# Two mixers of a one-core transformer: order of softmax scaling, weight splits and root steps on VectorE, and a place for four normed tiles

**Trace summary.** How to read it: one execution, slowest core, us unless ns; L and a number is a source line. 1 busy time by engine, 2 the same in 40 slices (tenths; PEclk the granted TensorE clock), 3 DMA queues, 4 the chain that set the end, 5 groups by cost and what they waited for, 6 DMA issues and landing times.

```text
span 4178.0 us, 51795 instructions
## 1 busy us (share of the span) xinstructions
PE 3935.1 (94%) x20450; PEld 3296.5 (79%) x20450; DVE 2536.0 (61%) x4082; ACT 1393.8 (33%) x1981; POOL 526.3 (13%) x529
## 2 busy tenths in 40 slices
PE   8999998899999999988999898889999989999998
PEld 6888875788878878667887678778888877887886
DVE  4666655664575566457743569857666466876335
ACT  2222323322242223233222238822211234863223
POOL 1000300300030012003001400032000051103001
PEclk8999998999999998899999999999999999999999
DMA  4454210243434432113432101112333102322221
GB/s 194 180 203 150 84 51 31 104 174 136 150 142 148 154 121 72 51 51 117 153 124 72 66 12 31 54 67 91 130 113 121 61 26 75 70 71 80 92 95 67
DMA packets 71230, 415.99 MB, mean 100 GB/s; under 512 B 8928, under 2 KB 12128, under 8 KB 30048
## 3 DMA queue, kind: packets, MB, share of 16 engines
q1 hardware_dynamic: 69744, 406.63, 27.6%
q10 hardware_dynamic: 1264, 6.29, 0.4%
HBM read 391.92 MB, written 2.10 MB: 94 GB/s over the span
## 4 chain that ended last, share of the span: by engine, by line
PE 78%; DVE 14%; ACT 3%; issue 3%; POOL 2%; DMA 1%; DVEq 0%; ACTq 0%; SPq 0%; POOLq 0%
PE ps L1788 23%; PE ps L1789 22%; PE ps L1790 22%; DVE w_lo L2542 2%; DVE nmax L3421 2%; PE ps L1782 1%; ACT w_hi L1183 1%; PE ps L2437 1%; POOL sq_h_lat L1007 1%; DVE gp_lo L3438 1%; DVE rstd_lat L2803 1%; DVE x_lat L2814 1%; DVE mp_lo L3438 1%; DVE x_lat L2825 1%; DVE gprob L3433 1%
## 5 line engine op out<-in xcount | busy, mean ns | idle before, releaser
L1788 PE MATMUL ps<-h_hi,w_lo 128*128 128x512 f32 (+1 forms) x2928 | 1129.3, 386 | 111.7 <-DVE h_lo L2833 65.1
L1790 PE MATMUL ps<-h_hi,w_hi 128*128 128x512 f32 (+1 forms) x2928 | 1101.3, 376 | 0.0
L1789 PE MATMUL ps<-h_lo,w_hi 128*128 128x512 f32 (+1 forms) x2856 | 1076.2, 377 | 0.0
L2542 DVE TENSOR_TENSOR w_lo<-raw,w_hi 128x2048 fp32r<-128x2048 f32 (+4 forms) x275 | 593.9, 2160 | 673.8 <-ACT w_hi L1183 673.0
L1183 ACT ACTIVATE w_hi<-raw 128x2048 fp32r<-128x2048 f32 (+4 forms) x275 | 482.5, 1755 | 1429.1 <-PE ps L1790 1245.1
L1788 PEld LDWEIGHTS ps<-h_hi,w_lo 128*128 128x128 f32 x2928 | 567.6, 194 | 228.6 <-DVE h_lo L2833 57.7
L1790 PEld LDWEIGHTS ps<-h_hi,w_hi 128*128 128x128 f32 x2928 | 567.0, 194 | 98.1
L1789 PEld LDWEIGHTS ps<-h_lo,w_hi 128*128 128x128 f32 x2856 | 554.4, 194 | 89.1 <-issue 1.0
L1788 PE MATMUL ps<-hid_hi,w_lo 128*128 128x512 f32 (+1 forms) x1272 | 501.2, 394 | 13.9 <-DVE w_lo L2542 6.6
L2560 DVE SCALAR_TENSOR_TENSOR ada_acc<-raw,c_act,ada_acc 128x256 f32<-128x256 f32 x1141 | 498.6, 481 | 16.8
L1790 PE MATMUL ps<-hid_hi,w_hi 128*128 128x512 f32 (+1 forms) x1272 | 491.8, 387 | 0.0
(11 more groups left out here) (457 smaller groups left out, 5922.7 us busy)
## 6 DMA issues: line engine op xcount, KB each, us to landing
raw<-ada SPq DMA_DIRECT2D x114, 1024.0 KB, 4.9
raw<-ffn_in SPq DMA_DIRECT2D x87, 1024.0 KB, 6.8
raw<-mlp_in SPq DMA_DIRECT2D x32, 1024.0 KB, 4.9
raw<-mlp_out SPq DMA_DIRECT2D x32, 1024.0 KB, 4.9
raw<-ffn_out SPq DMA_DIRECT2D x32, 768.0 KB, 4.5
raw<-ffn_out SPq DMA_DIRECT2D x32, 640.0 KB, 3.9
raw<-mix_p SPq DMA_DIRECT2D x14, 1024.0 KB, 4.9
raw<-mix_x SPq DMA_DIRECT2D x8, 1024.0 KB, 4.8
```

What stands on the lines that cost most here:

```text
L1788: eng.matmul(out, lo_w, hi_x, start=first, stop=False, skip_group_check=True)
L1789: eng.matmul(out, hi_w, lo_x, start=False, stop=False, skip_group_check=True)
L1790: return eng.matmul(out, hi_w, hi_x, start=False, stop=last, skip_group_check=True)
L2542: eng.tensor_tensor(w_lo[:, slot, 0:ln.width], raw[:, slot, 0:ln.width], w_hi[:, slot, 0:ln.width].bitcast(F32), ALU.subtract).then_inc(s_ ...
```

**Old kernel.**

| | before |
|---|---|
| median of 3 runs | 4169.49 us |
| the profiled execution: time, span | 4179.7 us, 4178.0 us |
| TensorE busy (matmul) | 3935.1 us, 94% |
| VectorE busy | 2536.0 us, 61% |
| ScalarE busy | 1393.8 us, 33% |
| GpSimd busy | 526.3 us, 13% |
| mean granted TensorE clock | 0.963 |
| chain that ended last | PE 78%, DVE 14%, ACT 3%, issue 3% |

**Computes.**

```python
proj = h @ mix_w_in[l]
p_ssd, p_fox, p_sc = jnp.split(proj, [SSD_IN, SSD_IN + FOX_IN], axis=-1)
y_ssd = mamba2_group(p_ssd, ...)   # chunked scan, gated by silu(z), RMS over 2 groups, times norm_g
y_fox = fox_group(p_fox, ...)      # causal softmax attention, 4 heads, 4 blocks of 128 queries
y_sc = shortconv_group(p_sc, ...)
y = jnp.concatenate([y_ssd, y_fox, y_sc], axis=-1) @ mix_w_out[l]
x = layer_norm(ALPHA * x + mod[:, 1, 2] * y, ln_g[l, 1], ln_b[l, 1])
...
# the end of mamba2_group
yg = yg * lax.rsqrt(jnp.mean(jnp.square(yg), axis=-1, keepdims=True) + RMS_EPS)
# fox_group, per block of queries
prob = jax.nn.softmax(jnp.where(mask, s, -jnp.inf), axis=-1)
outs.append(jnp.einsum("bhqk,bkhd->bqhd", prob.astype(v.dtype), v[:, :end]))
```

**Patch.** On VectorE `fox_norm` is called before the weight split of its slot instead of behind it. `root_mean_square`, which did everything in slot 24, is cut into pieces in slots 24, 25 and 26, behind the short convolution. The four normed tiles get high and low parts in places of their own, `y_hi` and `y_lo` (over tiles of `proj` and over scan buffers that are no longer in use), so that they can be rounded and split before the last projection tile has read `h_hi` and `h_lo`; `chunk` hands TensorE the right place. As `y_lo` lies over part of the context rows' buffer, those are loaded when `mix_out_1` has ended, in the queue behind the first loads of `ffn2_in_1_0`.

```diff
+        y_hi = place("y_hi", [P, 4, SEQ], F32R, used["proj"][0] + 4 * SEQ * Z)
+        y_lo = place("y_lo", [P, 4, SEQ], F32R, used["ss_mmat"][0])
...
+        def chunk(ln, st, k):
+
+            if ln.name.startswith("mix_out") and k < 4:
+                return y_hi[:, k, :], y_lo[:, k, :]
+            hi, lo = operand(ln, st)
+            return hi[:, k, 0:NT[st]], lo[:, k, 0:NT[st]]
...
+                    if ln.name == "ffn2_in_1_0":
+                        before = lin_of["mix_out_1"]
+                        eng.wait_ge(s_tile, before.t0 + DC)
+                        eng.dma_start(x_ctx[:, :, :], t_in["ctxT"].rearrange("(c p) t -> p c t", p=P)).then_inc(s_x, 16)
...
-                if item[0] == "lin" and item[1].name == "mix_out_1":
-
-                    ln = item[1]
-                    eng.wait_ge(s_tile, ln.t0 + 1)
-                    eng.dma_start(x_ctx[:, :, :], t_in["ctxT"].rearrange("(c p) t -> p c t", p=P)).then_inc(s_x, 16)
...
+                def rounded(t):
+
+                    eng.wait_ge(src[t][1], src[t][2])
+                    eng.activation(y_hi[:, t, :] if t < 4 else h_hi[:, t, :], src[t][0], ACT.Copy).then_inc(s_hhi, 1)
...
                 for t in range(4):
-                    src[t] = (proj[:, t, :], m_rn, 6 * M + 3 * (t // 2) + 2 + t % 2)
...
+                    rounded(t)
                 eng.wait_ge(s_tile, lp.t0 + NTILE)
-                for t in range(DC):
-                    eng.wait_ge(src[t][1], src[t][2])
-                    eng.activation(h_hi[:, t, :], src[t][0], ACT.Copy).then_inc(s_hhi, 1)
+                for t in range(4, DC):
+                    rounded(t)
...
-                def root_mean_square():
-
-                    for g in range(2):
-                        eng.wait_ge(m_sd, 2 * M + g + 1)
-                        r = ss[("lmat", "emat")[g]][:, :, :].rearrange("p a t -> p (a t)")
-                        eng.reciprocal(r, r).then_inc(m_rn, 1)
-                        eng.wait_ge(m_rn, 6 * M + 3 * g + 1)
-                        if g == 0:
-                            eng.wait_ge(m_gate, 4 * (M + 1))
-                            eng.wait_ge(m_ysq, 4 * (M + 1))
-                        for q in range(2):
-                            t = 2 * g + q
-                            eng.scalar_tensor_tensor(proj[:, t, :], proj[:, t, :], pc(f"norm_g_{l}", t), r, ALU.mult,
-                                                     ALU.mult).then_inc(m_rn, 1)
+                def root(g):
+
+                    return ss[("lmat", "emat")[g]][:, :, :].rearrange("p a t -> p (a t)")
+
+                def inverse_root(g):
+
+                    eng.wait_ge(m_sd, 2 * M + g + 1)
+                    eng.reciprocal(root(g), root(g)).then_inc(m_rn, 1)
+
+                def group_normed(g):
+
+                    eng.wait_ge(m_rn, 6 * M + 3 * g + 1)
+                    eng.wait_ge(m_gate, 4 * M + 2 * g + 2)
+                    eng.wait_ge(m_ysq, 4 * M + 2 * g + 2)
+                    for t in range(2 * g, 2 * g + 2):
+                        eng.scalar_tensor_tensor(proj[:, t, :], proj[:, t, :], pc(f"norm_g_{l}", t), root(g), ALU.mult,
+                                                 ALU.mult).then_inc(m_rn, 1)
+
+                def split(t):
+
+                    src = proj[:, (XBC + t if t < 4 else FQ + t - 4 if t < 6 else BG + t - 6), :]
+                    hi, lo = (y_hi, y_lo) if t < 4 else (h_hi, h_lo)
+                    eng.wait_ge(s_hhi, w.h_chunks + t + 1)
+                    eng.tensor_tensor(lo[:, t, :], src, hi[:, t, :].bitcast(F32), ALU.subtract).then_inc(s_hlo, 1)
 
                 for x in range(2 * NTILE):
+                    if x == 2 * NTILE - 1:
+                        for t in range(4):
+                            split(t)
                     if x % 2:
                         tile(x // 2)
...
+                    if mx.fox(x) is not None:
+                        fox_norm(mx.fox(x))
                     if x % 4 == 3 and x < 2 * NTILE - 1:
                         n = x // 4 + 2
                         if n < lp.n:
                             ahead(lp, n, n + 1)
                         else:
                             ahead(mx.out, n - lp.n, n - lp.n + 1)
-                    if mx.fox(x) is not None:
-                        fox_norm(mx.fox(x))
                     if x == S_GATE:
                         gate()
-                    if x == S_RMS:
-                        root_mean_square()
                     for t in range(2):
                         if x == 2 * (XIN - NX + t) + 2:
                             short_conv(t)
-                for t in range(DC):
-                    src = proj[:, (XBC + t if t < 4 else FQ + t - 4 if t < 6 else BG + t - 6), :]
-                    eng.wait_ge(s_hhi, w.h_chunks + t + 1)
-                    eng.tensor_tensor(h_lo[:, t, :], src, h_hi[:, t, :].bitcast(F32), ALU.subtract).then_inc(s_hlo, 1)
+                    if x == S_RMS:
+                        inverse_root(0)
+                    if x == S_RMS + 1:
+                        group_normed(0)
+                        inverse_root(1)
+                    if x == S_RMS + 2:
+                        group_normed(1)
+                for t in range(4, DC):
+                    split(t)
```

More of the change, by code:

```diff
@@ L387, in build @@
         assert after("fprobT") <= A
+        y_hi = place("y_hi", [P, 4, SEQ], F32R, used["proj"][0] + 4 * SEQ * Z)
+        y_lo = place("y_lo", [P, 4, SEQ], F32R, used["ss_mmat"][0])
+        assert after("y_lo") == used["state"][1] and used["y_hi"][0] >= used["sq_a_lat"][1]
         q_t = place("q_t", [P, DC, KEYS], F32, A)
@@ L1486, in fox_copy @@
                        .then_inc(m_fpt, 1)
+                src = {}
+                for t in range(4):
+                    src[t] = (proj[:, t, :], m_rn, 6 * M + 3 * (t // 2) + 2 + t % 2)
+                for t in range(2):
+                    src[4 + t] = (proj[:, FQ + t, :], m_fy, 16 * M + 8 * (t + 1))
+                    src[6 + t] = (proj[:, BG + t, :], s_evac, lp.e0 + NTILE - 1 + t)
+                def rounded(t):
+                    eng.wait_ge(src[t][1], src[t][2])
+                    eng.activation(y_hi[:, t, :] if t < 4 else h_hi[:, t, :], src[t][0], ACT.Copy).then_inc(s_hhi, 1)
                 for x in range(2 * NTILE):
@@ L1519, in mixer @@
                                            ACT.Sqrt, scale=1.0 / 256, bias=eps_t[:, 1:2]).then_inc(m_sd, 1)
-                src = {}
                 for t in range(4):
-                    src[t] = (proj[:, t, :], m_rn, 6 * M + 3 * (t // 2) + 2 + t % 2)
-                for t in range(2):
-                    src[4 + t] = (proj[:, FQ + t, :], m_fy, 16 * M + 8 * (t + 1))
-                    src[6 + t] = (proj[:, BG + t, :], s_evac, lp.e0 + NTILE - 1 + t)
+                    rounded(t)
                 eng.wait_ge(s_tile, lp.t0 + NTILE)
-                for t in range(DC):
-                    eng.wait_ge(src[t][1], src[t][2])
-                    eng.activation(h_hi[:, t, :], src[t][0], ACT.Copy).then_inc(s_hhi, 1)
+                for t in range(4, DC):
+                    rounded(t)
                 ahead(mx.out, 1, 2)
@@ L1837, in part_mm @@
                 def part_mm(u, q, part, k, bank):
-                    hi, lo = operand(ln, part.st)
+                    hi, lo = chunk(ln, part.st, k)
                     slot, ws = (ln.g0 + u) % 2, slice((q * ln.kc + k) * P, (q * ln.kc + k + 1) * P)
-                    return passes(ps[:, bank, part.cs], w_hi[:, slot, ws], w_lo[:, slot, ws], hi[:, k, part.cs],
-                                  lo[:, k, part.cs], k == 0, k == ln.kc - 1)
+                    return passes(ps[:, bank, part.cs], w_hi[:, slot, ws], w_lo[:, slot, ws], hi[:, part.cs],
+                                  lo[:, part.cs], k == 0, k == ln.kc - 1)
                 def after_norm(norm, before_it, closing):
@@ L1910, in main @@
                             for st in ln.streams:
-                                hi, lo = operand(ln, st)
                                 for k in range(ln.kc):
+                                    hi, lo = chunk(ln, st, k)
                                     ws = slice((q * ln.kc + k) * P, (q * ln.kc + k + 1) * P)
@@ L1916, in main @@
                                     mm = passes(ps[:, tile_bank(ln, tile, st), 0:NT[st]], w_hi[:, slot, ws],
-                                                w_lo[:, slot, ws], hi[:, k, 0:NT[st]], lo[:, k, 0:NT[st]], k == 0,
-                                                k == ln.kc - 1)
+                                                w_lo[:, slot, ws], hi, lo, k == 0, k == ln.kc - 1)
                             mm.then_inc(s_tile, 1)
@@ L1933, in then_norm @@
                                 mm = passes(ps[:, tile_bank(ln, m, st), 0:NT[st]], w_hi[:, slot, ws], w_lo[:, slot, ws],
-                                            hi[:, k, 0:NT[st]], lo[:, k, 0:NT[st]], k == 0, k == ln.kc - 1)
```

(1 more changed line is left out.)

**After the run.** The kernel now needs 1.1% less time.

The kernel after the change takes 4129.11 us (median of 4 runs, 4126.86 to 4130.45) against 4168.24 us before: 39.1 us less, ratio 0.9894 with a 95% interval of 0.9874 to 0.9913. On a second chip both kernels were run again: 4121.90 against 4171.65 us, 49.7 us less, ratio 0.9881 (0.9851 to 0.9911). The forecast was a gain of about 50 us, to 4120. The two intervals, about 36 to 53 us and 37 to 62 us, overlap.

What follows compares the result with a forecast made beforehand. TensorE was taken to set the pace in the two mixers, except where VectorE's results are late. 9.8 + 10 + 3.5 = 23 to 25 us per mixer, twice, about 50 of 4169.5, gave 4120 us, between 4102 and 4142 (8 chances in 10).

Steps and rivals of the forecast that it cites:

- The stops: TensorE's 3.28 us stops at the transposes of slots 11, 15 and 19 should vanish, 9.8 us per mixer.
- The clock behind the stops: Behind these stops about 9, 12 and 3 us run at half clock; of 12 us lost per mixer, 10 return.
- The sum: 9.8 + 10 + 3.5 = 23 to 25 us per mixer, twice: about 50 us of 4169.5.
- The tail: Before the output projection, which starts at about 724 instead of 729.9; 3.5 of 6 us per mixer counted.
- The fear for the clock: TensorE still stops twice in the tail, about 2 and 3 us, which can halve the clock at the projection's start.
- the copy that comes sooner: In the tail, the small copy TensorE waits 7.76 us for comes some 6 us earlier.
- the four chunks that are split ahead of the last tile: The first four chunks of the output projection are split before the last tile arrives; no size of their own.
- The later load of the context rows: Loading the context rows later costs nothing, as nothing near it waits for them.

**Why the prediction was right in its direction and cause, and where its sizes were off.**

**Main cause.** In three slots of each mixer the softmax probabilities were scaled on VectorE behind a weight split of 2.29 us. TensorE stopped each time for 3.28 us, and behind each stop its granted clock fell from 1.00 (2.4 GHz) to 0.50 (1.2 GHz) for some us: it was 0.54 over 605 to 615 us, 0.50 over 640 to 645 and 0.66 over 675 to 680. With only the scaling moved ahead of the split, the kernel before went from 4177.4 to 4131.0 us. That is 46 us, about what the whole change gives (39.1 us in one comparison, 49.7 in another).

**The stops go, as said.** The forecast was that all three vanish, 9.8 us per mixer, and that the split loses nothing. In the trace after, no transpose waits for VectorE, and the split still starts when ScalarE's rounding ends.

**The clock behind the stops, as said in kind.** The forecast was that the stops cost more than their length and that 10 of 12 us per mixer come back. With TensorE kept at work by 12 matmuls of no use in each stop, while VectorE's results came as late as before, the clock stayed at 1.00, the stretch from first to last scaling fell from 123.3 to 111.1 us, and the kernel from 4177.4 to 4147.2 us. So in the trace that the forecast was read from, 12.2 us per mixer were the clock, and 10.6 us (111.1 to 100.5) the stops. The page "TensorE: Matmul & The Clock Gate" of the Trainium skill, section "What's actually happening", says that a hardware monitor halves TensorE's clock according to how busy it has lately been. By that rule the filled stops keep the clock, and the trace agrees: 1.00 with the stops filled, 0.50 without.

**The clock's part is not the same in every execution.** The sum used 12 us per mixer, read from one trace, whose execution took 4179.7 us, some 10 above the median. In a second trace of the same kernel the stretch was 115.5 us in the first mixer and 123.5 in the second: above the 111.1 us of filled stops, the clock cost 4.4 us in one and 12.4 in the other. That the clock's part can be 8 us smaller in a mixer was left out of the forecast's reasoning. The medians do not show that it was sized too high: with the scaling alone moved they give 46.4 us, where the trace's stretches give 2 x 22.8 = 45.6, and with the stops filled 30.3, where they give 2 x 12.2 = 24.4. How the low clock was spread over the timed runs was not seen.

**The tail: a term that was too small.** The tail is the time from the last scaling to the first matmul of the output projection. Of some 6 us the forecast left 3.5 per mixer, for fear of a lower clock when the projection starts. The tail went from 20.7 to 13.8 us, 6.9 us. The copy that TensorE waited 7.76 us for comes 6.2 us sooner. The forecast did not count that the clock was low behind that stop too (0.60 over 722 to 728 us): the matmuls from there to the second stop took 6.2 us, and take 4.0 after the change, at 1.00. The second stop takes 1.5 us of this back, as it grew from 1.54 to 3.04 us: 6.2 + 2.1 - 1.5 = 6.8.

**The fear for the clock was right in kind.** Over the first 5 us of the projection the clock was 1.00 in all eight mixers of the four traces with the old tail, behind a stop of 1.54 us. In the four traces with a shorter tail, behind a stop of 3.04 to 3.80 us, it was between 0.50 and 0.72 in seven mixers of eight, and 1.00 in one. A clock of 0.66 over 5 us is 1.7 us lost, and one of 0.50 is 2.5 us; so by an estimate from these windows some 5 of the 6.9 us stay. The change of the tail alone, with the scaling behind the split as before, took 8.2 us off the kernel (4177.4 to 4169.2, with an interval of about 2 to 13 us), where 2 x (6.9 - 1.7) = 10.4 us would be left by this estimate.

**What brings the tail: told wrongly in part.** The forecast gave the credit to two things, the copy that comes sooner and the four chunks that are split ahead of the last tile. With the scaling moved and the root steps spread, but no places of their own for the normed tiles, the tail is already 14.5 us. The places bring 0.7 us per mixer, the one VectorE operation of 0.69 us that they let the split overtake, since VectorE is busy without a gap before it.

**The later load of the context rows shows no cost, as said.** It goes out at 1852.0 us in the trace after and at 1863.6 in that of before, lands in 5.8 and 8.6 us, and no instruction waits for it.

**The sum was near, for partly other reasons.** The forecast's terms, 9.8 + 10 + 3.5 = 23.3 us per mixer, make 46.6 us for two and were rounded up to 50. The traces show 29.7 us per mixer (288.0 to 228.7 us for both) against the first trace of the kernel before, and 25.7 (280.1 to 228.7) against the second. So the stops and the clock were nearly right, the tail was too small, and the spread of the other stages was not in the sum. The 49.7 us of the second comparison lie at the forecast, the 39.1 of the first below it. Why these two differ stays open. The stages outside the mixers alone took 3883.7 to 3897.6 us in eight traces, and the first comparison has four executions on each side; its interval, about 36 to 53 us, holds both gains.

**What to carry to other kernels.**

Where an engine's queue holds a long task with no hurry (a weight split of 2.3 us) and a short one that TensorE needs next (0.4 us), put the short one first. The price of the wrong order, in the time from first to last scaling, was here 1.5 to 2.3 times the waits themselves (15.0 and 22.8 us for 9.8), as the clock fell behind each wait; a probe that fills the wait with throw-away matmuls tells the two apart in one run. Before a sum is taken from a trace, compare the profiled execution with the median, and take a second trace: the low clock behind the same stops cost 4.4 us in one mixer and 12.4 in another. And look at the stops that are left: one that grows from 1.5 to 3.0 us can bring the low clock to a stage that did not have it.

**What the runs showed of the hardware that was not expected.**

- The second stop of a mixer, 3.28 us at the same place in the program, lowered the clock for a few us in one mixer (0.66 in the 5 us behind it, then 1.00) and for over 10 us in the other (0.50, 0.50, then 0.68), in one execution.
- Matmuls whose result nobody reads made a kernel faster: 72 of them took 30 us off 4177.
- At the start of the output projection a stop of 3.04 us left the clock at 1.00 in one mixer (up to 708 us) and was followed by 0.72 over 5 us in the other. Over four traces, stops of 3.04 to 3.80 us at this place were followed by 0.50 to 0.72 seven times in eight, and stops of 1.54 us, over four other traces, never.
